# The order of VectorE's jobs in the memory stage of a decoder layer: updates first, drains a slot later, the convolution's steps dealt out

## What was changed

VectorE's turn `s` in the memory stage starts with the sample state update, the state update and the head output; the decay, normalise and score jobs follow. The drain of filler `s` moves from the end of turn `s` to the end of turn `s + 1`, ahead of the convolution's steps. The twelve steps of one channel tile (three each for blocks 0, 1, 2 and for the samples, written as block 3) stood in three lumps behind the fillers `(2, 0)`, `(2, 1)`, `(2, 2)`, of 3, 6 and 3 steps; now they stand behind five fillers, in pieces of 2, 3, 3, 2 and 2. The operations, their shapes and the other engines' programs are the same.

```diff
+CONV_AFTER = {(2, 0): [(0, 0), (0, 1)], (2, 1): [(3, 0), (0, 2), (3, 1)], (2, 2): [(1, 0), (3, 2), (1, 1)], (0, 0): [(2, 0), (1, 2)], (0, 1): [(2, 1), (2, 2)]}
...
-        def conv_piece(f):
-
-            if f[0] != "cv" or f[2] != 2:
+        def conv_op(j, b, i):
+
+            if b == 3:
+                out, src = ctmp[:, 0:64].rearrange("p (b t) -> p b t", t=4), psx[:, :, i:i + 4]
+            else:
+                c0, c1 = (66, BLK[1][0]) if b == 0 else (BLK[b][0], BLK[b][0] + BLK[b][1])
+                out, src = ctmp[:, c0:c1], Csb[:, c0 - 2 + i:c1 - 2 + i]
+            if i == 0:
+                if j > 0:
+                    drained(("cv", j - 1, 0, 0 if b == 3 else b))
+                if b == 3:
+                    e.wait_ge(pl.h, pl.at(("psx", j)))
+                else:
+                    drained(("cv", j, 2, b))
+                e.tensor_scalar(out=out, in0=src, scalar1=wcv(j, 0), scalar2=None, op0=ALU.mult).then_inc(*step())
+            else:
+                e.scalar_tensor_tensor(out=out, in0=src, scalar=wcv(j, i), in1=out, op0=ALU.mult, op1=ALU.add).then_inc(*step(("convs", j) if (b, i) == (2, 2) else ("samples", j) if (b, i) == (3, 2) else None))
+
+        def conv_pieces(f):
+
+            if f[0] != "cv":
                 return
-            _, j, q, b = f
-            if j > 0:
-                drained(("cv", j - 1, 0, b))
-            own()
-            drained(f)
-            if b == 1:
-                e.wait_ge(pl.h, pl.at(("psx", j)))
-                conv3(ctmp[:, 0:64].rearrange("p (b t) -> p b t", t=4), lambda o: psx[:, :, o:o + 4], wcv, j, ("samples", j))
-            c0, c1 = (66, BLK[1][0]) if b == 0 else (BLK[b][0], BLK[b][0] + BLK[b][1])
-            conv3(ctmp[:, c0:c1], lambda o: Csb[:, c0 - 2 + o:c1 - 2 + o], wcv, j, ("convs", j))
+            for k, (b, i) in enumerate(CONV_AFTER.get((f[2], f[3]), [])):
+                own()
+                conv_op(f[1], b, i)
...
         for s in range(NSLOT + 1):
+            if s - 1 in STEP_AT:
+                sample_state(*STEP_AT[s - 1])
+            if s - 1 in U_AT:
+                state_update(*U_AT[s - 1])
+            if s in HO_AT:
+                head_out(*HO_AT[s])
             if s - 1 in KT_AT:
                 decay_in(*KT_AT[s - 1])
...
                 scores(*S_AT[s - 1])
             if s - 1 in SS_AT:
                 sample_scores(SS_AT[s - 1])
-            if s - 1 in STEP_AT:
-                sample_state(*STEP_AT[s - 1])
-            if s - 1 in U_AT:
-                state_update(*U_AT[s - 1])
             if s in FIN_AT:
                 statistics(*FIN_AT[s])
-            if s in HO_AT:
-                head_out(*HO_AT[s])
...
             if 1 <= s <= len(FILL):
-                conv_piece(FILL[s - 1])
-            if s < len(FILL):
-                filler(FILL[s])
+                filler(FILL[s - 1])
+                conv_pieces(FILL[s - 1])
```

## What the kernel has to compute

```python
u = _layernorm(x) * (1.0 + sc1) + sh1
p = u @ w_in                          # split into bg, cg, hc, q, k, v, o, gates
yc, conv_new = _causal_dwconv(cg * hc, conv_buf, w_conv)      # width 3
y_conv = bg * yc
hm, C1, n1, m1 = _mlstm(qh, kh, vh, log_i, log_f, C0, n0, m0) # 4 heads of 256
y_mlstm = jax.nn.sigmoid(o) * _layernorm(hm) * w_mh_norm
mix = jnp.concatenate([y_conv, y_mlstm], axis=-1) @ w_out
x = _layernorm(ALPHA * x + (1.0 + g1) * mix) * ln1_g + ln1_b
# then the channel sub-layer: up-projection, convolution, silu(a) * g, down-projection

# _mlstm, per chunk:
s = jnp.einsum('bhtd,bhsd->bhts', qq, kk) * dw
num = jnp.einsum('bhts,bhse->bhte', s, vv) + inter[..., None] * jnp.einsum('bhtd,bhde->bhte', qq, C)
C_new = dc[..., None, None] * C + jnp.einsum('bhs,bhsd,bhse->bhde', wc, kk, vv)
```

## Where the time went without the edit

| What | Value |
|---|---|
| Time, median of 3 (lowest, highest) | 2222.97 us (2222.39, 2223.7) |
| Profiled execution: its time, span of the slowest core | 2217.61 us, 2216.1 us |
| TensorE matmul busy over the span | 1953.3 us, 88% |
| VectorE, ScalarE, GpSimd busy over the span | 901.8, 503.3, 255.0 us |
| Memory stage, 508 to 985 us: TensorE, VectorE, ScalarE busy | 434.49, 263.63, 199.15 us |
| Chain that ended last, share of the span: PE, DVE, DMA | 71%, 9%, 8% |

### One profiled run, no edit

How to read it: one execution, slowest core, us unless ns; L and a number is a source line. 1 busy time by engine, 2 the same in 40 slices (tenths; PEclk the granted TensorE clock), 3 DMA queues, 4 the chain that set the end, 5 groups by cost and what they waited for, 6 DMA issues and landing times.

```text
span 2216.1 us, 34222 instructions; the slowest of 8 cores (2194.3 to 2216.1 us)
## 1 busy us (share of the span) xinstructions
PE 1953.3 (88%) x11790; PEld 1071.3 (48%) x11790; DVE 901.8 (41%) x1842; ACT 503.3 (23%) x1155; POOL 255.0 (12%) x381
## 2 busy tenths in 40 slices
PE   1445989999999998988777999999999999899997
PEld 1213444445555555544334666666666664344443
DVE  3402631002655555556773443433433431311157
ACT  1202421224344443520344111111211110000000
POOL 1100110001001010103230101111001110101000
PEclk9976989999999999999898999999999999999999
DMA  9996889685848597684377538887425555469585
GB/s 188 187 149 137 162 118 133 96 114 71 154 77 148 92 166 130 123 166 140 114 142 124 82 47 115 115 114 95 60 39 77 77 77 93 88 145 172 98 191 212
DMA packets 311352, 267.28 MB, mean 121 GB/s; under 512 B 59720, under 2 KB 296072, under 8 KB 305160
## 3 DMA queue, kind: packets, MB, share of 16 engines
q0 software_dynamic: 256720, 157.33, 54.1%
q1 hardware_dynamic: 54464, 107.76, 15.5%
HBM read 379.07 MB, written 43.31 MB: 191 GB/s over the span
## 4 chain that ended last, share of the span: by engine, by line
PE 71%; DVE 9%; DMA 8%; issue 5%; ACT 4%; another core or an unknown queue 1%; DVEq 1%; SPq 0%; POOL 0%; ACTq 0%; POOLq 0%
PE ps L974 28%; PE ps L1036 15%; PE ps L670 9%; PE ps L726 9%; PE ps L709 3%; DMA XT<-xp 2%; DMA R<-w_ada 2%; ACT uT L1744 2%; DMA D<-w_down 1%; DMA R2b<-w_ada 1%; DVE stt L1065 1%; PE ps L584 1%; PE ps L749 1%; DMA C0f<-C 1%
## 5 line engine op out<-in xcount | busy, mean ns | idle before, releaser
L1036 PE MATMUL ps<-D,zT 128*128 128x512 bf16 (+1 forms) x1584 | 350.1, 383 | 10.3 <-DMA D<-w_down 8.8
L726 PE MATMUL ps<-uT,R 128*128 128x364 bf16 x1920 | 330.4, 327 | 0.0
L974 PE MATMUL ps<-uT,WB 128*128 128x364 bf16 x1728 | 267.9, 316 | 0.0
L974 PE MATMUL ps<-uT,WC 128*128 128x364 bf16 x1728 | 267.9, 316 | 0.0
L1036 PEld LDWEIGHTS ps<-D,zT 128*128 128x128 bf16 (+1 forms) x1584 | 155.6, 100 | 204.7 <-issue 29.0
L726 PEld LDWEIGHTS ps<-uT,R 128*128 128x128 bf16 x1920 | 183.5, 99 | 115.1 <-issue 15.4
L974 PEld LDWEIGHTS ps<-uT,WB 128*128 128x128 bf16 x1728 | 166.7, 97 | 100.6 <-issue 1.7
L974 PEld LDWEIGHTS ps<-uT,WC 128*128 128x128 bf16 x1728 | 167.1, 97 | 98.9
L670 PE MATMUL ps<-R,uT 128*128 128x512 bf16 (+1 forms) x576 | 132.9, 387 | 0.0
L1628 DVE TENSOR_SCALAR abuf<-abuf,small 128x4 f32<-128x4 f32 x44 | 10.1, 229 | 293.1 <-ACT abuf L2005 293.1
L670 PE MATMUL ps<-R,uTp 128*128 128x512 bf16 x512 | 120.9, 392 | 9.5 <-DMA R<-w_in 9.5
(11 more groups left out here) (338 smaller groups left out, 2269.0 us busy)
## 6 DMA issues: line engine op xcount, KB each, us to landing
WB<-w_up POOLq DMA_DIRECT2D x18, 1024.0 KB, 11.4
WC<-w_up POOLq DMA_DIRECT2D x18, 1024.0 KB, 12.3
R<-w_ada POOLq DMA_DIRECT2D x16, 1024.0 KB, 25.5
XT<-xp SPq DMA_DIRECT2D x16, 1024.0 KB, 12.0
R<-w_in POOLq DMA_DIRECT2D x16, 1024.0 KB, 21.1
C0f<-C SPq DMA_DIRECT2D x64, 256.0 KB, 5.8
o_sC<-C0f SPq DMA_DIRECT2D x64, 256.0 KB, 5.5
R2a<-w_ada POOLq DMA_DIRECT2D x12, 1024.0 KB, 12.8
```

What stands on the lines that cost most here:

```text
L726: m = e.matmul(PSt[bank][:, 0:bn], lhsT=WT[SLOT[u]][:, k, c0:c0 + 128], rhs=uT[:, k, b0:b0 + bn], start=(k == 0), stop=(k == KC - 1))
L974: m = e.matmul(PSt[bank][:, 0:bn], lhsT=WT[SLOT[u]][:, k, c0:c0 + 128], rhs=uT[:, k, b0:b0 + bn], start=(k == 0), stop=(k == KC - 1))
L1036: m = e.matmul(PSt[bank][0:rows, :], lhsT=zT[:, k0 + k, col_of(t):col_of(t) + rows], rhs=WT[SLOT[u]][:, k, :], start=(g == 0 and k == 0), ...
```

## On the chip

The edit saved 1.0% of the run time.

The kernel became faster: the ratio of its time to the time of before is 0.9897, 95% interval 0.9873 to 0.9921. With 2222.84 us before that is 2200 us. The median over all four executions is higher, since two of them had one die at a granted clock of 0.8 to 0.9; the comparison leaves these out and rests on the other two, 2201.4 and 2198.7 us. The profiled execution took 2201.4 us (2217.61 before), its slowest core's span is 2199.9 us (2216.1).

A forecast was written before the change was run, and what follows sets the result against it. The prediction took TensorE to bound the memory stage. From 2223 us it took off 29 us of waits and 10 us of clock and added 2 us for the later drain: 2186 us, range 2166 to 2210.

The forecast's parts named there:

- The stage and its bound: Memory stage, 508 to 985 us of the profiled core: TensorE bounds it, busy 434.5 of 477 us, VectorE only 263.6.
- Both jobs stand late in the turn, putting them first removes four fifths of 36.1 us: Memory stage: TensorE's waits for two PSUM banks, 24.8 and 11.3 us; jobs first and steps dealt out would remove 29 us.
- VectorE has idle time to spare: Memory stage: drains come a slot later, but fillers rotate over three banks, leaving a slot of slack, and VectorE has idle time.
- Shorter stalls give back 10 us of clock: Memory stage, convolution slots with stalls: granted clock 0.89 from 570 to 630 us; shorter stalls would return 10 us over the stage.
- The later drain costs about 2 us at the end of the stage: End of memory stage: the first early output group needs the last filler drained, now after one more turn's jobs, about 2 us.
- The loads of C0f: Memory stage: these loads already hold ScalarE up now and then; a denser stage may show them more; no size, left to range.
- The way it could have ended slower: Memory stage: decay, normalise and score jobs delay TensorE 1 us in most of 36 chunks, stalls half gone: 2236 us; chance slower 0.07.
- the later stages just move forward: Stages after the memory stage: bound by TensorE, they should just move forward; no gain or loss counted.

## Looking back

### Why the prediction was right in direction and range, and too high in gain

The prediction was 2186 us, in a range of 2166 to 2210; measured were 2200 us, a gain of 23 us where 37 were forecast. That the time lay in the range owes something to the range, 44 us wide: the largest term of the sum, 29 us of waits, was 12 us too large, and the reorder that it rested on in part brought nothing by itself.

**The main cause.** The gain comes from dealing the convolution's twelve steps to five slots. Made alone, that edit brought the kernel to 0.9903 of its time before (0.9886 to 0.9919); the whole change brought it to 0.9897. It took 10.7 us off TensorE's waits in the memory stage (38.1 to 27.4, medians of the cores) and 11.4 us off the fillers, the blocks of 16 matmuls, that ran at a lowered clock behind a wait (13.3 to 1.9). Moving the sample state update, the state update and the head output to the front of VectorE's turn brought nothing when made alone (1.0014), and draining the fillers a slot later cost 0.5% alone (1.0049).

**The stage and its bound: right.** TensorE sets the pace of the memory stage, and its stalls for banks that VectorE frees were where the time lay. The stretch from the first to the last filler went from 469.4 to 444.0 us (medians of the cores), and that is the gain.

**"Both jobs stand late in the turn, putting them first removes four fifths of 36.1 us": this step failed.** The two jobs are the sample step's update of C0f, whose PSUM bank the state update's matmuls wait for, and the head output, whose bank the key transposes wait for. The state update's wait, 24.8 us, did vanish. But the key transposes' wait, 11.3 us, which was to shrink too, is 13.2 us after. Over the fillers' stretch TensorE's waits fell from 38.1 to 20.8 us: 17 us, not 29. With the new order alone they did not fall at all, 38.1 us: on core 1 the state update waited 9 us instead of 25, the key transposes 20 instead of 11, and the scores' bank added 7. VectorE works its jobs off one after another, and TensorE needs several of them in the same slot; moving one ahead moves another back. What helped was less work in the fullest turns. A stall that is left shows this, in order of time on core 1 of the kernel after:

```profile
607.47 2.63 PE L727 MATMUL ps<-uT,R 128*128 128x364 bf16 x16
...
608.25 0.41 DVE L1297 TENSOR_SCALAR ctmp<-Csb,small 128x364 f32<-128x364 f32 x1 [0.41 <-DVEq L1278]
608.76 0.28 DVE L1299 SCALAR_TENSOR_TENSOR ctmp<-psx,small,ctmp 128x64 f32<-128x64 f32 x1
609.15 0.60 DVE L1299 SCALAR_TENSOR_TENSOR ctmp<-Csb,small,ctmp 128x364 f32<-128x364 f32 x1
609.85 0.75 DVE L1367 SCALAR_TENSOR_TENSOR Cst<-Cst,EXOmain,ps 128x512 f32<-128x512 f32 x1
610.51 0.21 DVE L1369 SCALAR_TENSOR_TENSOR nst<-nst,EXOmain,ps 128x2 f32<-128x2 f32 x1
611.27 0.61 DVE L1387 SCALAR_TENSOR_TENSOR yT<-ps,small,sig 128x128 bf16<-128x128 bf16 x2 [0.54 <-DVE nst L1369]
...
612.02 0.27 PE L741 MATMUL ps<-identb,KX 128*128 128x128 bf16 x2 [1.92 <-DVE yT L1387]
```

The filler ends at 610.10. VectorE's turn could have begun with the filler, at 607.47, but three steps of the turn before ran until 609.75. The head output, now near the front, still ends at 611.88, and TensorE waits 1.92 us.

**"VectorE has idle time to spare": true on average only.** It is busy for 264 of 477 us, but in the convolution slots the work of one turn runs into the next. With the twelve steps left out altogether the key transposes' wait fell to 2.7 us, the fillers' stretch to 423.4 us and the time to 0.9807. So the steps, dealt as they are, still cost some 0.9% of the time.

**"Shorter stalls give back 10 us of clock": right in kind and about right in size.** The fillers' stretch shrank by 25.4 us and the waits by 17.3, which leaves 8 us for work that runs faster. It is seen directly: what the slow fillers (over 2.8 us where 2.64 is usual) lose fell from 13.3 to 4.8 us, medians of the eight cores (13.5 to 8.2 on core 1, 14.7 to 5.4 on core 3). Here lies also how the dealing alone could win almost as much: its waits are larger, 27.4 us, but in the two large groups each is at most 1.3 us (single waits for ScalarE's copy of C0f reach 3.9), and its slow fillers lose 1.9 us only. In the kernel before, 63 of the 64 fillers that came behind a wait of 2.6 to 3.8 us ran slow, over the eight cores, and 8 of the 49 behind one of 1.0 to 1.5 us. The Trainium skill, page "TensorE: Matmul & The Clock Gate", section "HAM oscillation — how this bites in real kernels", says that a wait which lets the clock gate close makes the work behind it start at the low clock, and that this is paid at each such wait. The trace agrees for the long waits of the kernel before. For the shorter ones of the kernel after it does so only in part: on core 1, waits of 1.41 and 1.92 us were followed by fillers of 4.32 and 4.67 us, but waits of 1.90 and 2.14 us by fillers of 2.64.

**"The later drain costs about 2 us at the end of the stage": this term was mis-sized.** The pause from the last filler's last start to the first early output group grew from 3.5 to 8.7 us, by 5.2. The prediction counted the drain and forgot that dealing the steps out also moves steps into the stage's last turns. In the kernel before, the later drain alone made the pause 6.3 us, the dealt steps alone 6.3 us as well. With the last drain of the changed kernel put back it was still 7.1 us; with the steps left out it was 5.9. The tail of the stage on core 1 of the kernel after:

```profile
954.91 2.64 PE L727 MATMUL ps<-uT,R 128*128 128x364 bf16 x16
...
960.87 1.31 DVE L1299 SCALAR_TENSOR_TENSOR ctmp<-Csb,small,ctmp 128x364 f32<-128x364 f32 x2
962.10 0.53 DVE L1356 TENSOR_SCALAR hnS<-ps,scfS 64x256 bf16<-64x256 f32 x1
962.97 0.55 DVE L1356 TENSOR_SCALAR hn<-ps,scf 128x256 bf16<-128x256 f32 x1 [0.34 <-DVE hnS L1356]
963.85 0.54 DVE L1281 TENSOR_TENSOR yT<-ps,ctmp 128x364 bf16<-128x364 f32 x1 [0.34 <-DVEq L1358]
965.80 5.66 PE L710 MATMUL ps<-W,yT 128*68 128x512 bf16 x14 [8.25 <-issue]
```

Statistics, steps, both normalise jobs and then the drain stand between the last filler's end at 957.55 and the output group at 965.80. The group starts 1.41 us after the drain's end, 1.56 in the kernel before. It runs slow, 5.66 us for 14 matmuls where the next takes 3.19; in the kernel before it took 4.87, so this costs 0.8 us more.

**The loads of C0f: small, as left to the range.** Their median time to landing was 5.4 to 5.8 us on the cores before and is 5.3 to 7.0 us after (5.8 and 7.0 on core 1), and TensorE's wait behind ScalarE's copy of them went from at most 0.5 us on any core to 2.8 us on core 1 and 4.4 us on core 3. That is the smaller part of the 20.8 us that are left.

**The way it could have ended slower**, by jobs behind the updates making TensorE wait for scores and numerators, did not come: no wait of TensorE at a numerator is listed, and for the scores' bank it waited 2.2 us on core 1 and 3.1 on core 3 in the full change, 1.0 before. With the new order alone, beside the old lumps, such a wait did appear, 7.1 us.

**What stays open.** The prediction had the later stages just move forward. They took some 4 us more after than before (medians), and the down-projection was 1 to 7 us longer than before in all the other kernels too, also in those whose memory stage was not shorter. Why the later drain alone made TensorE's waits longer, 41.0 us instead of 38.1, was not followed up either.

### What to carry to other kernels

Where an in-order engine frees several banks for TensorE in each slot, compare its work per slot with the slot, not its busy share with the stage; a lump of optional work is to be spread before anything is reordered, as reordering beside the lumps only moved the wait to another bank here. The longest single stall counts beside the sum of stalls, for it took the clock with it in 63 of 64 cases. And when work is dealt to later slots, follow it to the last slot of the stage, where nothing hides it.

### What the runs showed of the hardware that was not expected

Waits far shorter than the long ones of before were at times followed by the low clock. In the kernel after, 23 of the 69 fillers that came behind a wait of 1.2 to 2.6 us ran slow, over the eight cores. The length of the wait alone does not decide it. At the same point of the stage, behind the same wait of 1.92 us, the next filler took 4.67 us on core 1 and 2.64 us on core 3:

```profile
615.08 4.67 PE L727 MATMUL ps<-uT,R 128*128 128x364 bf16 x16
```

```profile
611.85 0.27 PE L741 MATMUL ps<-identb,KX 128*128 128x128 bf16 x2 [1.92 <-DVE yT L1387]
...
613.77 2.64 PE L727 MATMUL ps<-uT,R 128*128 128x364 bf16 x16
```

In the kernel with the steps dealt alone, only 1 of 79 fillers behind a wait of 0.9 to 1.2 us ran slow. Core 1 of it has two slow fillers, one behind its wait of 3.7 us and one behind 1.3 us. So 27.4 us of waits cost 1.9 us of slow fillers in that kernel, and 20.8 us cost 4.8 us in the kernel after (medians of the cores, 0 to 4.8 and 1.6 to 8.2).
